# Later value products for three pairs, output weight stores a tile later, and three lower parts made by GpSimd in a stick-breaking attention kernel

## The chip, the cores and the metric

The kernel runs on one core of a Trainium2 chip. Its time is the device time of one execution in microseconds (us). Five engines work at once, each on its own list of instructions: TensorE (PE; its weight loads are listed as PEld), VectorE (DVE), ScalarE (ACT), GpSimd (POOL) and SyncE (SP). They wait for each other by semaphores, and DMA queues move data between the chip's buffers and device memory. ScalarE and SyncE both issue DMAs here (ACTq and SPq in the rows). TensorE's clock is granted by a throttle; the profile gives the granted clock as a share of full speed.

## The reference

A trunk of two layers over x (1024 tokens of width 1024, float32): first stick-breaking attention, then an HGRN2 layer. Only the first one is touched by the change. Cut to what matters:

```python
def stick_breaking_layer(h, norm_gain, w_in, q_gain, k_gain, w_out):
    u = rms_norm(h, norm_gain)
    q, k, v, gate = jnp.split(u @ w_in, 4, axis=-1)          # 8 heads of 128
    q = rms_norm(split_heads(q, 8), q_gain)
    k = rms_norm(split_heads(k, 8), k_gain)
    v = split_heads(v, 8)
    o = merge_heads(stick_breaking_attention(q, k, v))
    return (o * jax.nn.silu(gate)) @ w_out

# per head and block of 128 queries, z = q k^T * 128 ** -0.5, causal: s < t
log_beta   = log_sigmoid(z)
log_skip_j = where(causal, log_sigmoid(-z), 0)
log_skip   = cumsum(log_skip_j, reverse=True) - log_skip_j
weights    = where(causal, exp(log_beta + log_skip), 0)      # beta * product of (1 - beta)
out        = weights @ v
```

The result is added to x, and the HGRN2 layer follows with projections and recurrences of its own.

## The kernel before, in words

Each float32 matrix product is made of three TensorE products of a "hi" part (rounded) and a "lo" part (what the rounding left): hi by hi, lo by hi and hi by lo. So everything that TensorE multiplies needs two further operations first: one makes hi, one makes lo from the value and hi. In most places ScalarE makes hi and VectorE lo.

The attention layer is a chain of steps. In the step of head h, TensorE projects the q, k, v and the gate of head n = h + 1 while the attention of head h goes on between these products. A step has ten "uses" i: 0 to 7 are row tiles of 128 tokens (24 products of 384 columns: q, k and v), 8 and 9 are the two halves of the gate (24 products of 512 columns). I call all of them tiles. After each of the tiles 0 to 7 ScalarE copies the projection to a_raw (L835), VectorE sums squares of q and k (L1052), GpSimd makes the inverse norms and scales k with them (L1124 to L1136), and VectorE makes v_hi and v_lo (L1055, L1057).

The attention of a head is cut into eight order-tiles k = 0 to 7, which are query tiles of 640, 768, 896, 1024, 384, 512, 128 and 256 keys (ORDER is 4, 5, 6, 7, 2, 3, 0, 1). Each goes through these stages:

- scores k: TensorE multiplies q and k (L1205 to L1209), ScalarE takes two sigmoids (L743, L745), VectorE runs a scan over 1 - beta (L926), multiplies it in (L930) and transposes blocks of 32 (L937, "flip").
- the carry: SyncE stores the flip in device memory (L602) and reads half of it back transposed (L565); ScalarE's queue issues the other half at its stage "read k", which waits for the store.
- settle k: ScalarE rounds what came back to a_wt_hi (L774), and VectorE makes a_wt_lo (L976, "refine").
- outputs m: TensorE multiplies the weights of order-tiles 2m and 2m + 1, "pair m", with v (the a_p_o products, L28 to L30), and VectorE multiplies the result with the gate (L993).

Where these stages stand is written in tables, one for each kind of step, with entries "before" a tile's projection, "mid" (halfway through it) and "after" it. TensorE, ScalarE and VectorE all walk through the same table in their own order, so an entry's place decides what each engine does ahead of it. FIRST is the step without attention; PLAIN serves heads 0 to 5, SQUEEZED head 6, LAST head 7. In PLAIN before, settle k stands before tile k + 2 (for k = 2 and 4: in the middle of tile 4 and 6), scores k before tile k, read k in the middle of tile k + 1, outputs 0 and 1 in the middle of tiles 4 and 6, and outputs 2 and 3 after tiles 7 and 9.

In heads 1 to 4 (the "middle heads" below; a loop on the chip) the step has one more job: it splits a quarter of the output weights into hi and lo, in four halves of 128x512. SyncE loads a half, ScalarE makes hi (L278) and GpSimd lo (L286, split_half_lo) at the end of tiles 0, 1, 5 and 6, and SyncE stores both (store_half, which waits for GpSimd's part). SyncE's list for a step is carry_all: it goes through the carries k = 0 to 7 in turn, and SPLITS_AFTER tells behind which carry a half is loaded or stored. A store that waits therefore holds up the next carry.

Of the kernel before, what the change touches and what calls it, by code (L numbers as in the profile page):

```python
# [12 lines left out]
P = 128  # L13
# [3 lines left out]
TILES = SEQ // P  # L17
# [15 lines left out]
def build_trunk(nc, x, sb_norm, sb_w_in, sb_q_gain, sb_k_gain, sb_w_out,  # L33
# [9 lines left out]
    with ExitStack() as ctx:  # L43
        def sb(name, shape, dt=F32, into=ctx):
            return into.enter_context(nc.sbuf_tensor(name, shape, dt))
# [279 lines left out]
def build_attention(nc, c, small_inputs, x, gain, stage, m_in, link, w_in, w_out, ut_hi, ut_lo,  # L325
# [21 lines left out]
    FIRST = {"before": {}, "mid": {}, "after": {}}  # L347
    LATE = (4, 6)
    PLAIN = {"before": {k: ([("settle", 0, k - 2)] if k >= 2 and k not in LATE else []) +
                        ([("scores", 0, k)] if k < TILES else []) for k in range(USES)},  # L350
             "mid": {k: [("read", 0, k - 1)] +
                        ([("outputs", 0, k // 2 - 2), ("settle", 0, k - 2)] if k in LATE else [])
                     for k in range(1, TILES + 1)},
             "after": {k: [("outputs", 0, (k - 3) // 2)] for k in (7, 9)}}
    SQUEEZED = {"before": {0: [("scores", 0, 0), ("scores", 0, 1)],
# [28 lines left out]
    SPLIT_AT = [0, 1, 5, 6]  # L384
    SPLITS_AFTER = {0: ("store", 0), 1: ("store", 1), 3: ("load", 2), 4: ("load", 3), 5: ("store", 2), 6: ("store", 3)}
    TURN_AT = 5
# [4 lines left out]
    with ExitStack() as ctx:  # L391
        def sb(name, shape, dt=F32):
            return ctx.enter_context(nc.sbuf_tensor("a_" + name, shape, dt))
# [483 lines left out]
        def _(dve):  # L877
# [126 lines left out]
            def step(h, b, plan, projects):  # L1004
                n, nb = h + 1, 1 - b
                for i in range(USES):
# [33 lines left out]
                    if projects and kind == "qkv":  # L1040
                        dve.wait_ge(raw_ready, NAT * n + t + 1)

                        if t >= 2 or not known_first(n):
                            dve.wait_ge(mean_ready, NAT * n + t - 1)
                        if not (isinstance(n, int) and n < 2):
                            dve.wait_ge(o_done, PAIRS * (n - 1))
                        if t >= 1 or not known_first(n):
                            dve.wait_ge(sums_ready, 2 * (NAT * n + t))
                        for part in range(2):
                            if part == 1:  # L1050
# [3 lines left out]
                                                     sum_sq[t % 2][:, part:part + 1]).then_inc(sums_ready, 1)  # L1054
                        dve.tensor_copy(v_hi[nb][:, t, :], raw[t % 4][:, 2, :]).then_inc(v_hi_ready, 1)  # L1055
                        dve.wait_ge(v_hi_ready, NAT * n + t + 1)
                        dve.tensor_tensor(v_lo[nb][:, t, :], raw[t % 4][:, 2, :], v_hi[nb][:, t, :].bitcast(F32),  # L1057
                                          ALU.subtract).then_inc(v_ready, 1)
                    if projects and i == (5 if plan is PLAIN else 3):
                        split_lo(n, 3)  # L1060
# [21 lines left out]
        def _(pool):  # L1082
# [26 lines left out]
            def step(h, b, plan, projects):  # L1109
# [3 lines left out]
                for i in range(NAT):  # L1113
# [1351 lines left out]
```

## Time and profile before

| | |
|---|---|
| three runs | 1171.34, 1170.71 and 1173.5 us; median 1171.34 |
| profiled execution | 1173.11 us, of which the span from its first to its last instruction is 1171.4 |
| mean granted clock | 0.996 |
| attention layer | about the first 537 us |
| starts of the steps of heads 0 to 6 (first scores) | 67.1, 127.4, 190.6, 253.5, 318.4, 384.6, 444.2 us |

A row of the timeline gives the start, the duration, the engine, the line, the operation with its output and inputs, and in brackets how long the engine had been idle before it and what it waited for. A step is about 60 us long, and those of heads 1 to 4 take 3 to 6 us more than that of head 0 or 5. Durations in the rows come from one execution, whose own time is 1.8 us above the median.

### The profile page before, as it was taken

To read this page: it belongs to the slowest core of one execution; us is meant where nothing else is said; L and a number is where in the kernel's file an instruction comes from. 1 tells how busy PE (TensorE), PEld (TensorE's weight loads), DVE (VectorE), ACT (ScalarE), POOL (GpSimd) and SP (SyncE) were. 2 spreads that over 40 slices of the span, in tenths; PEclk is the share of its full clock that TensorE was granted. 3 is DMA by queue.
4 is the path that set the end of the run, shared out by engine and by line. 5 is a ranking of instruction groups with operands and counts; after the bars stand their busy time and mean duration, and the time that the engine had idled before them with its cause. 6 is when DMAs were issued, how large, how long until landed. Compare 5 with 4: busy or idle time off the path is not lost. (4 is left out here: it accounts for less than half of the span.)

```text
span 1171.4 us, 19851 instructions
## 1 busy us (share of the span) xinstructions
PE 1147.8 (98%) x7012; PEld 1052.1 (90%) x7012; DVE 830.2 (71%) x1620; ACT 418.1 (36%) x887; POOL 181.3 (15%) x360
## 2 busy tenths in 40 slices
PE   8999999999998999999999999999999999999998
PEld 7999998988898999888888989898999999999787
DVE  5668787858686886774444778888888888788421
ACT  5544454444444544552222222323232322222200
POOL 2412332323243121111003100000000000000000
PEclk9999999999998999999999999999999999999999
DMA  8243555555644431066632110314242421117441
GB/s 251 55 120 101 156 173 164 168 149 169 191 145 144 136 118 46 1 250 211 195 108 73 54 37 25 111 64 145 72 135 77 131 87 41 46 37 297 148 139 72
DMA packets 145214, 141.78 MB, mean 121 GB/s; under 512 B 19936, under 2 KB 117472, under 8 KB 145120
## 3 DMA queue, kind: packets, MB, share of 16 engines
q1 hardware_dynamic: 106336, 120.88, 31.6%
q10 hardware_dynamic: 38784, 19.67, 6.3%
q8 instruction: 56, 0.92, 0.3%
q14 instruction: 38, 0.31, 0.1%
HBM read 93.86 MB, written 46.66 MB: 120 GB/s over the span
## 5 line engine op out<-in xcount | busy, mean ns | idle before, releaser
L28 PE MATMUL p_proj<-w_qkv_hi,ut_hi 128*128 128x384 f32 x504 | 173.0, 343 | 0.4 <-DVE ut_lo L914 0.4
L30 PE MATMUL p_proj<-w_qkv_hi,ut_lo 128*128 128x384 f32 x504 | 169.1, 336 | 0.0
L29 PE MATMUL p_proj<-w_qkv_lo,ut_hi 128*128 128x384 f32 x504 | 169.0, 335 | 0.0
L28 PE MATMUL p_proj<-w_ig_hi,next_hi 128*128 128x256 f32 x512 | 145.5, 284 | 0.0
L29 PE MATMUL p_proj<-w_ig_lo,next_hi 128*128 128x256 f32 x512 | 143.1, 279 | 0.0
L30 PE MATMUL p_proj<-w_ig_hi,next_lo 128*128 128x256 f32 x512 | 143.0, 279 | 0.0
L28 PE MATMUL p_proj<-next_hi,w_qf_hi 128*128 128x512 f32 x282 | 113.2, 401 | 0.0
L926 DVE TENSOR_TENSOR_SCAN a_skip<-a_skip,a_diagonal 128x641 f32<-128x641 f32 (+3 forms) x64 | 87.9, 1373 | 33.5 <-ACT a_beta L745 28.3
L30 PE MATMUL p_proj<-next_hi,w_qf_lo 128*128 128x512 f32 x282 | 110.1, 390 | 0.0
L29 PE MATMUL p_proj<-next_lo,w_qf_hi 128*128 128x512 f32 x282 | 109.9, 390 | 0.0
L28 PEld LDWEIGHTS p_proj<-w_qkv_hi,ut_hi 128*128 128x128 f32 x504 | 95.1, 189 | 1.3 <-issue 0.6
L28 PEld LDWEIGHTS p_proj<-w_ig_hi,next_hi 128*128 128x128 f32 x512 | 96.2, 188 | 0.0
L29 PEld LDWEIGHTS p_proj<-w_ig_lo,next_hi 128*128 128x128 f32 x512 | 96.2, 188 | 0.0
L30 PEld LDWEIGHTS p_proj<-w_ig_hi,next_lo 128*128 128x128 f32 x512 | 96.0, 188 | 0.0
L29 PEld LDWEIGHTS p_proj<-w_qkv_lo,ut_hi 128*128 128x128 f32 x504 | 95.2, 189 | 0.7
L30 PEld LDWEIGHTS p_proj<-w_qkv_hi,ut_lo 128*128 128x128 f32 x504 | 94.7, 188 | 0.0
L2227 POOL TENSOR_TENSOR g_sum_eps<-g_sum_sq,head_eps 128x8 f32<-128x8 f32 x8 | 1.6, 200 | 428.7 <-ACT g_k_turned L1848 428.7
L774 ACT ACTIVATE a_wt_hi<-a_beta 128x640 fp32r<-128x640 f32 (+7 forms) x48 | 32.9, 685 | 94.4 <-issue 39.6
L1124 POOL TENSOR_TENSOR a_mean_sq<-a_sum_sq,head_eps 128x2 f32<-128x2 f32 x64 | 12.7, 198 | 337.7 <-DVE a_sum_sq L1052 337.7
L30 PEld LDWEIGHTS p_proj<-next_hi,w_qf_lo 128*128 128x128 f32 x282 | 52.9, 188 | 11.6
L29 PEld LDWEIGHTS p_proj<-next_lo,w_qf_hi 128*128 128x128 f32 x282 | 53.1, 188 | 10.0
L835 ACT ACTIVATE a_raw<-p_proj 128x384 f32<-128x384 f32 x64 | 31.4, 491 | 85.6 <-PE p_proj L30 60.0
(259 smaller groups left out, 2832.8 us busy)
## 6 DMA issues: line engine op xcount, KB each, us to landing
stage<-in_hg_w_in_dram SPq DMA_DIRECT2D x32, 512.0 KB, 4.5
stage<-in_sb_w_in_dram ACTq DMA_DIRECT2D x24, 512.0 KB, 5.4
w_out_hi_scratch<-m_in SPq DMA_DIRECT2D x32, 256.0 KB, 2.1
w_out_lo_scratch<-m_in SPq DMA_DIRECT2D x32, 256.0 KB, 2.3
m_in<-mixed_scratch SPq DMA_DIRECT2D x12, 448.0 KB, 5.7
a_gated<-in_x_dram SPq DMA_DIRECT2D x8, 512.0 KB, 3.7
m_in<-in_sb_w_out_dram SPq DMA_DIRECT2D x16, 256.0 KB, 3.5
ut_hi<-w_out_hi_scratch SPq DMA_DIRECT2D x8, 512.0 KB, 8.3
```

The lines of the kernel that those rows point to most:

```text
L28: pe.matmul(out, w_hi, m_hi, start=start, stop=False, skip_group_check=True)
L29: pe.matmul(out, w_hi, m_lo, start=False, stop=False, skip_group_check=True)
L30: return pe.matmul(out, w_lo, m_hi, start=False, stop=stop, skip_group_check=True)
L774: act.activation(slot_of(wt_hi, h, k), flipped_blocks(h, k), ACT.Copy).then_inc(wt_hi_ready, Z_UNITS[tile_of(h, k)])
L835: act.activation(raw[t % 4][:, :, :], p_proj[i % 2][:, 0:3, :], ACT.Copy).then_inc(raw_ready, 1)
L926: dve.tensor_tensor_scan(chain, chain, diagonal[:, SEQ - width:SEQ + 1][:, ::-1], 0.0, ALU.mult, ALU.add).then_inc(scan_done, 1)
L1124: pool.tensor_tensor(mean_sq[i % 2][:, :], sum_sq[i % 2][:, :], c["head_eps"][:, 0:2], ALU.add).then_inc(mean_ready, 1)
L2227: pool.tensor_tensor(sum_eps[:, :], sum_sq[:, :], c["head_eps"][:, :], ALU.add).then_inc(rms_ready, 1)
```

## The change

- The PLAIN table is written out. Outputs 1 moves from the middle of tile 6 to its end, outputs 2 from the end of tile 7 to the middle of tile 8 (the first gate half), outputs 3 from the end of tile 9 to the middle of tile 0 of the next step (also in the step of head 6). Settle 3 moves from before tile 5 to its middle, settle 4 from the middle of tile 6 to before tile 7, settles 5, 6 and 7 from before tiles 7, 8 and 9 to their middles; in 7 and 8 they stand behind the reads of order-tiles 6 and 7.
- SPLITS_AFTER: stores 0 and 1 come behind the carries 1 and 2 instead of 0 and 1. The other four entries stay.
- v_hi and v_lo are made by GpSimd, in all steps, behind the scaling of k. There v_hi is a product with a constant tile "one".
- The lower part of the gate weights (128x1024) is made by GpSimd in the PLAIN steps, at tile 5, ahead of the split of the output weights' third half.

```diff
-    PLAIN = {"before": {k: ([("settle", 0, k - 2)] if k >= 2 and k not in LATE else []) +
-                        ([("scores", 0, k)] if k < TILES else []) for k in range(USES)},
-             "mid": {k: [("read", 0, k - 1)] +
-                        ([("outputs", 0, k // 2 - 2), ("settle", 0, k - 2)] if k in LATE else [])
-                     for k in range(1, TILES + 1)},
-             "after": {k: [("outputs", 0, (k - 3) // 2)] for k in (7, 9)}}
+    PLAIN = {"before": {0: [("scores", 0, 0)],
...
+             "mid": {0: [("outputs", -1, 3)],
...
+                     5: [("read", 0, 4), ("settle", 0, 3)],
+                     6: [("read", 0, 5)],
+                     7: [("read", 0, 6), ("settle", 0, 5)],
+                     8: [("read", 0, 7), ("outputs", 0, 2), ("settle", 0, 6)],
+                     9: [("settle", 0, 7)]},
+             "after": {6: [("outputs", 0, 1)]}}
...
-    SPLITS_AFTER = {0: ("store", 0), 1: ("store", 1), 3: ("load", 2), 4: ("load", 3), 5: ("store", 2), 6: ("store", 3)}
+    SPLITS_AFTER = {1: ("store", 0), 2: ("store", 1), 3: ("load", 2), 4: ("load", 3), 5: ("store", 2), 6: ("store", 3)}
...
-                        dve.tensor_copy(v_hi[nb][:, t, :], raw[t % 4][:, 2, :]).then_inc(v_hi_ready, 1)
-                        dve.wait_ge(v_hi_ready, NAT * n + t + 1)
-                        dve.tensor_tensor(v_lo[nb][:, t, :], raw[t % 4][:, 2, :], v_hi[nb][:, t, :].bitcast(F32),
-                                          ALU.subtract).then_inc(v_ready, 1)
-                    if projects and i == (5 if plan is PLAIN else 3):
+                    if projects and plan is not PLAIN and i == 3:
                         split_lo(n, 3)
...
+                    if not (isinstance(n, int) and n < 2):
+                        pool.wait_ge(o_done, PAIRS * (n - 1))
+                    pool.tensor_tensor(v_hi[nb][:, i, :], raw[i % 4][:, 2, :], c["one"][:, 0:1].to_broadcast([P, P]),
+                                       ALU.mult).then_inc(v_hi_ready, 1)
+                    pool.wait_ge(v_hi_ready, NAT * n + i + 1)
+                    pool.tensor_tensor(v_lo[nb][:, i, :], raw[i % 4][:, 2, :], v_hi[nb][:, i, :].bitcast(F32),
+                                       ALU.subtract).then_inc(v_ready, 1)
+                    if plan is PLAIN and i == 5:
+                        pool.wait_ge(w_hi_ready[3], n + 1)
+                        pool.tensor_tensor(w_gate_lo[:, :, :], stage[3][:, :, :], w_gate_hi[:, :, :].bitcast(F32),
+                                           ALU.subtract).then_inc(w_ready[3], 1)
                     if splits_rows(h) and i in SPLIT_AT:
                         split_half_lo(pool, m_in, link, h - 1, SPLIT_AT.index(i))
```

VectorE around tile 5 of a middle head, before: the refine of order-tile 3 (1024 wide) comes first, then the scan, the product and the flip of order-tile 5 and the lower q and k.

```order
L976 TENSOR_TENSOR a_wt_lo<-a_beta,a_wt_hi 128x1024
L924 REGISTER_ALU
L926 SCALAR_TENSOR_TENSOR a_skip<-a_skip,a_diagonal 128x513
L930 TENSOR_TENSOR a_beta<-a_beta,a_skip 128x512
L937 STREAM_TRANSPOSE a_skip<-a_beta 128x4x4x32
L1027 REGISTER_ALU
L1032 TENSOR_TENSOR a_qt_lo<-a_p_turn,a_qt_hi 128x256
L1034 SCALAR_TENSOR_TENSOR a_kt_lo<-a_p_turn,qk_gain,a_kt_hi 128x256
```

The same place after. The lines of the file have moved: L989 is the refine, L939 the scan, L943 the product, L950 the flip.

```order
L937 REGISTER_ALU
L939 SCALAR_TENSOR_TENSOR a_skip<-a_skip,a_diagonal 128x513
L943 TENSOR_TENSOR a_beta<-a_beta,a_skip 128x512
L950 STREAM_TRANSPOSE a_skip<-a_beta 128x4x4x32
L1040 REGISTER_ALU
L1045 TENSOR_TENSOR a_qt_lo<-a_p_turn,a_qt_hi 128x256
L1047 SCALAR_TENSOR_TENSOR a_kt_lo<-a_p_turn,qk_gain,a_kt_hi 128x256
L989 TENSOR_TENSOR a_wt_lo<-a_beta,a_wt_hi 128x1024
```

The refine of order-tile 3 now stands behind all that VectorE does for order-tile 5 and behind the lower q and k, and directly ahead of the squares of tile 5.

ScalarE from tile 6 to tile 7 of a middle head, before: the rounding of order-tile 5's weights (128x4x128, L774) stands ahead of tile 7's scores, and read 6 (the two DMAs of 32x4x32, L565) comes after these.

```order
L774 ACTIVATE a_wt_hi<-a_beta 128x4x128
L725 REGISTER_ALU
L743 ACTIVATE a_skip<-a_p_z,a_inv_rms_1 128x256
L745 ACTIVATE a_beta<-a_p_z,a_inv_rms_1 128x256
L816 REGISTER_ALU
L823 ACTIVATE a_qt_hi<-a_p_turn 128x256
L825 ACTIVATE a_kt_hi<-a_p_turn,qk_gain 128x256
L761 REGISTER_ALU
L565 DMA a_beta<-flips_scratch 32x4x32 x2
L830 REGISTER_ALU
L834 REGISTER_ALU
L835 ACTIVATE a_raw<-p_proj 128x384
```

After, from the same place on (L787 is the rounding, L578 a read, L756 and L758 the sigmoids):

```order
L756 ACTIVATE a_skip<-a_p_z,a_inv_rms_1 128x256
L758 ACTIVATE a_beta<-a_p_z,a_inv_rms_1 128x256
L829 REGISTER_ALU
L836 ACTIVATE a_qt_hi<-a_p_turn 128x256
L838 ACTIVATE a_kt_hi<-a_p_turn,qk_gain 128x256
L774 REGISTER_ALU
L578 DMA a_beta<-flips_scratch 32x4x32 x2
L784 ISA
L787 ACTIVATE a_wt_hi<-a_beta 128x4x128
L843 REGISTER_ALU
L847 REGISTER_ALU
L848 ACTIVATE a_raw<-p_proj 128x384
```

The rounding of order-tile 5 has moved behind the sigmoids of order-tile 7, the copies of q and k, and read 6, so it comes directly ahead of the copy of tile 7 (L848).

GpSimd at tile 5 of a middle head, before: statistics, the scaling of k (L1136), then the third half of the output weights (L286).

```order
L1121 ISA
L1124 TENSOR_TENSOR a_mean_sq<-a_sum_sq,head_eps 128x2
L1126 REGISTER_ALU
L1129 TENSOR_TENSOR a_inv_rms_5<-a_mean_sq,minus_half 128x2
L1131 REGISTER_ALU
L1132 TENSOR_TENSOR a_inv_rms_5<-a_inv_rms_5,minus_one 128x1
L1136 TENSOR_TENSOR a_raw<-a_raw,a_inv_rms_5 128x128
L285 REGISTER_ALU
L286 TENSOR_TENSOR m_in<-m_in 128x512
```

After (L1144 is the scaling of k, L287 the split):

```order
L1132 TENSOR_TENSOR a_mean_sq<-a_sum_sq,head_eps 128x2
L1134 REGISTER_ALU
L1137 TENSOR_TENSOR a_inv_rms_5<-a_mean_sq,minus_half 128x2
L1139 REGISTER_ALU
L1140 TENSOR_TENSOR a_inv_rms_5<-a_inv_rms_5,minus_one 128x1
L1144 TENSOR_TENSOR a_raw<-a_raw,a_inv_rms_5 128x128
L1148 TENSOR_TENSOR a_v_hi<-a_raw,one 128x128
L1151 TENSOR_TENSOR a_v_lo<-a_raw,a_v_hi 128x128
L1154 REGISTER_ALU
L1155 TENSOR_TENSOR w_gate_lo<-stage,w_gate_hi 128x1024
L286 REGISTER_ALU
L287 TENSOR_TENSOR m_in<-m_in 128x512
```

Three operations have come between the scaling of k and the split: the values' two parts and the gate weights' lower part.

## Rows read from the trace of the kernel before

**Rows 1.** The page, parts 1 and 2: busy time by engine; granted clock in 40 slices
```profile
PE 1147.8 (98%) x7012; PEld 1052.1 (90%) x7012; DVE 830.2 (71%) x1620; ACT 418.1 (36%) x887; POOL 181.3 (15%) x360
...
PEclk9999999999998999999999999999999999999999
```

**Rows 2.** Waits of TensorE: engine, line, releaser: us in total, times, longest us
```profile
PE a_p_o L28 <- DVE a_wt_lo L976: 12.5, 10, 3.0
```

**Rows 3.** Timeline of TensorE: start us, us, engine, line, op, count, [idle before]
```profile
165.05 0.39 PE L28 MATMUL a_p_o<-a_wt_hi,a_v_hi 128*128 128x256 f32 x1 [1.14 <-DVE a_wt_lo L976]
...
189.85 0.39 PE L28 MATMUL a_p_o<-a_wt_hi,a_v_hi 128*128 128x256 f32 x1 [1.39 <-DVE a_wt_lo L976]
...
228.54 0.39 PE L28 MATMUL a_p_o<-a_wt_hi,a_v_hi 128*128 128x256 f32 x1 [1.47 <-DVE a_wt_lo L976]
...
231.45 0.39 PE L28 MATMUL p_proj<-w_qkv_hi,ut_hi 128*128 128x384 f32 x1
...
233.59 0.28 PE L1205 MATMUL a_p_z<-a_kt_hi,a_qt_hi 128*128 128x256 f32 x1
...
238.55 0.28 PE L28 MATMUL a_p_o<-a_wt_hi,a_v_hi 128*128 128x256 f32 x1
...
239.91 0.44 PE L28 MATMUL p_proj<-ut_hi,w_gate_hi 128*128 128x512 f32 x1
...
252.71 0.39 PE L28 MATMUL a_p_o<-a_wt_hi,a_v_hi 128*128 128x256 f32 x1 [1.21 <-DVE a_wt_lo L976]
...
357.85 0.58 PE L28 MATMUL a_p_o<-a_wt_hi,a_v_hi 128*128 128x256 f32 x1 [2.98 <-DVE a_wt_lo L976]
...
383.80 0.39 PE L28 MATMUL a_p_o<-a_wt_hi,a_v_hi 128*128 128x256 f32 x1 [0.33 <-DVE a_wt_lo L976]
```

**Rows 4.** Windows: PE, PEld, DVE, ACT, POOL busy (count), granted clock, DMA share, GB/s
```profile
358.00:364.00 6.00, 6.00 (x28) 6.00 (x29) 5.79 (x15) 3.14 (x7) 2.12 (x5) 0.52 0.61 206
```

**Rows 5.** Timeline of VectorE in the step of head 2
```profile
205.53 2.04 DVE L926 TENSOR_TENSOR_SCAN a_skip<-a_skip,a_diagonal 128x897 f32<-128x897 f32 x1
...
223.60 1.09 DVE L976 TENSOR_TENSOR a_wt_lo<-a_beta,a_wt_hi 128x896 fp32r<-128x896 f32 x1 [0.65 <-ACT a_wt_hi L774]
...
227.26 1.23 DVE L976 TENSOR_TENSOR a_wt_lo<-a_beta,a_wt_hi 128x1024 fp32r<-128x1024 f32 x1 [1.56 <-ACT a_wt_hi L774]
228.41 1.22 DVE L926 TENSOR_TENSOR_SCAN a_skip<-a_skip,a_diagonal 128x513 f32<-128x513 f32 x1
...
231.71 0.28 DVE L1052 CUSTOM_DVE_ANT_0 a_squares<-a_raw 128x128 f32<-128x128 f32 x1
...
237.14 0.70 DVE L976 TENSOR_TENSOR a_wt_lo<-a_beta,a_wt_hi 128x512 fp32r<-128x512 f32 x1
```

**Rows 6.** Timeline of ScalarE in the step of head 2 (ACTq issues DMAs)
```profile
227.07 0.67 ACT L743 ACTIVATE a_skip<-p_pair,a_inv_rms 128x512 f32<-128x512 f32 x1
...
235.85 0.63 ACT L774 ACTIVATE a_wt_hi<-a_beta 128x512 fp32r<-128x512 f32 x1 [0.34 <-DMA a_beta<-flips_scratch]
...
239.92 0.49 ACT L835 ACTIVATE a_raw<-p_proj 128x384 f32<-128x384 f32 x1 [1.99 <-issue]
```

**Rows 7.** Timeline of GpSimd in the step of head 2
```profile
205.65 2.12 POOL L1136 TENSOR_TENSOR a_raw<-a_raw,a_inv_rms 128x128 f32<-128x128 f32 x1
...
232.41 0.20 POOL L1124 TENSOR_TENSOR a_mean_sq<-a_sum_sq,head_eps 128x2 f32<-128x2 f32 x1 [5.51 <-DVE a_sum_sq L1052]
...
234.45 1.34 POOL L286 TENSOR_TENSOR m_in<-m_in 128x512 fp32r<-128x512 f32 x1
```

**Rows 8.** Groups by line: engine, op, shapes, count | busy us, mean ns | idle
```profile
L1136 POOL TENSOR_TENSOR a_raw<-a_raw,a_inv_rms 128x128 f32<-128x128 f32 x64 | 33.0, 515 | 0.0
...
L1057 DVE TENSOR_TENSOR a_v_lo<-a_raw,a_v_hi 128x128 fp32r<-128x128 f32 x48 | 14.1, 294 | 1.6
...
L1055 DVE CAST a_v_hi<-a_raw 128x128 fp32r<-128x128 f32 x48 | 10.7, 222 | 0.0
...
L884 DVE TENSOR_TENSOR w_gate_lo<-stage,w_gate_hi 128x1024 fp32r<-128x1024 f32 x6 | 7.4, 1239 | 0.0
```

More of the change, by code:

```diff
@@ L50, in build_trunk @@
             "minus_one": sb("minus_one", [P, 1]),
+            "one": sb("one", [P, 1]),
             "head_eps": sb("head_eps", [P, TILES]),
@@ L347, in build_attention @@
     FIRST = {"before": {}, "mid": {}, "after": {}}
-    LATE = (4, 6)
-    PLAIN = {"before": {k: ([("settle", 0, k - 2)] if k >= 2 and k not in LATE else []) +
-                        ([("scores", 0, k)] if k < TILES else []) for k in range(USES)},
-             "mid": {k: [("read", 0, k - 1)] +
-                        ([("outputs", 0, k // 2 - 2), ("settle", 0, k - 2)] if k in LATE else [])
-                     for k in range(1, TILES + 1)},
-             "after": {k: [("outputs", 0, (k - 3) // 2)] for k in (7, 9)}}
+    PLAIN = {"before": {0: [("scores", 0, 0)],
+                        1: [("scores", 0, 1)],
+                        2: [("settle", 0, 0), ("scores", 0, 2)],
+                        3: [("settle", 0, 1), ("scores", 0, 3)],
+                        4: [("scores", 0, 4)],
+                        5: [("scores", 0, 5)],
+                        6: [("scores", 0, 6)],
+                        7: [("settle", 0, 4), ("scores", 0, 7)]},
+             "mid": {0: [("outputs", -1, 3)],
+                     1: [("read", 0, 0)],
+                     2: [("read", 0, 1)],
+                     3: [("read", 0, 2)],
+                     4: [("read", 0, 3), ("outputs", 0, 0), ("settle", 0, 2)],
+                     5: [("read", 0, 4), ("settle", 0, 3)],
[4 more added lines that the diff above has]
+             "after": {6: [("outputs", 0, 1)]}}
     SQUEEZED = {"before": {0: [("scores", 0, 0), ("scores", 0, 1)],
@@ L364, in build_attention @@
                            9: [("mixed", 0, 0), ("mixed", 0, 1)]},
-                "mid": {},
+                "mid": {0: [("outputs", -1, 3)]},
                 "after": {1: [("outputs", 0, 0)],
@@ L1044, in step @@
                             dve.wait_ge(mean_ready, NAT * n + t - 1)
-                        if not (isinstance(n, int) and n < 2):
-                            dve.wait_ge(o_done, PAIRS * (n - 1))
                         if t >= 1 or not known_first(n):
@@ L1101, in _ @@
             pool.memset(c["minus_one"][:, :], -1.0)
+            pool.memset(c["one"][:, :], 1.0)
             pool.memset(c["head_eps"][:, :], RMS_EPS * P).then_inc(pool_made, 1)
```

## The prediction, made before the changed kernel was run

> **What bounds the kernel now.** I read the busy table first: TensorE is busy for 1147.8 of 1171.4 us, VectorE for 71%, GpSimd for 15% [rows 1]. An edit therefore pays only where TensorE waits or where its clock falls, and an edit that takes work from VectorE pays only through such a wait. The second view is the list of TensorE's waits: the value products (a_p_o) waited 12.5 us in 10 waits for the weights' lower part a_wt_lo, which VectorE makes [rows 2]. That is nearly all the idle time the edited part of the program has. The timeline of TensorE places these waits [rows 3]. All but two of them (0.37 and 0.19 us) lie in the four middle heads, 1 to 4, which also split the output weights. Pair 1 stands in the middle of tile 6 and waited 1.14, 1.47, 1.89 and 2.98 (the third is the remainder of the 12.5); pair 3 stands after tile 9 and waited 1.39, 1.21, 1.52 and 0.33. Pair 2, after tile 7, hardly waits: in head 2 it starts at 238.55 with no idle. The wait of 2.98 has an echo: in 358 to 364 us TensorE was busy all the time, at a granted clock of 0.52 [rows 4], that is at 1.2 instead of 2.4 GHz; at full clock that work would have taken half of it, so the fall cost 6.00 x 0.48 = 2.9 us. The waits of 1.1 to 1.9 show no such echo: of the page's 40 slices up to the end of the attention only the thirteenth, 351 to 381 us, is granted less than 9 tenths [rows 1]. In all, 12 + 2.9 us can be won here.
>
> **Pair 3, half a tile and more later.** It moves from after tile 9 into the middle of the next head's first tile. Its longest wait was 1.5, and the half tile that now comes first takes 233.59 - 231.45 = 2.14 [rows 3]. What has to be ready stays in its order but for the last settle, which now stands behind the turned q and k of tile 9; there is room for that. I take all four waits as gone: -4.5 us. If the cover were missing, they would come back, at most as they are.
>
> **Pair 1, half a tile later, with its weights later too.** I work it out in head 2. The settle of order-tile 3 (ScalarE's a_wt_hi, then VectorE's a_wt_lo, the "refine") moves behind order-tile 5's sigmoids, scan, product, flip and the lower q and k. The refine of tile 2 ends at 223.60 + 1.09 = 224.69 [rows 5]; ScalarE's sigmoids of 5 need it, so they start 0.1 later instead of at 227.07 [rows 6]. From their start to the scan's is 228.41 - 227.07 = 1.34; from there to the first squares 231.71 - 228.41 = 3.30; then the refine of 1.23 [rows 5] and 0.3 for a disturbed step on the way. It ends at 231.0; call this R. It was 228.5 before, so the edit makes the weights 2.5 late. TensorE would have come to pair 1 at 228.54 - 1.47 = 227.07; now it first does the other half of tile 6 (233.59 - 231.45 = 2.14) and has had the six products of pair 3 ahead of it (a quarter of 2.91, 0.73): 229.9. So 1.1 of the 1.47 stays, about 4.4 in four heads in place of 7.5: -3.1 us. The two other heads have nothing, as before.
>
> **Pair 2, half a gate tile later, and a new chain.** TensorE wants it at R + 2.91 (pair 1) + 4.96 (tile 7 with its scores, 233.59 to 238.55) + 2.9 (half of a gate tile: (252.71 - 1.21 - 239.91)/2 = 5.8 for one) = R + 10.8 [rows 3]. Its weights come from the settle of order-tile 5. That stood ahead of tile 7's scores; now it stands on ScalarE behind "read 6", which waits until SyncE has stored flip 6. SyncE does that behind the store of output-weight part 2, and that store waits for GpSimd's split (L286). And GpSimd gets more to do just ahead of this split. So GpSimd, which delayed nobody, is put into the path of pair 2. Its chain in a middle head: GpSimd starts its tile 5 when VectorE's squares are done, 232.41 - 231.71 = 0.7 behind R; from there to the split were 234.45 - 232.41 = 2.04 [rows 7]. GpSimd had been idle for 5.51 ahead of that, so nothing piles up from the tile before. New are the two parts of the values, taken at the 0.515 of its other 128x128 operation, 1.0 together, and the gate weights' lower part of 128x1024. No row shows GpSimd do that one: VectorE's 1.24 [rows 8] is one end, twice the split's 1.34 = 2.7 [rows 7] the other; a line through 0.515 at 128 and 1.34 at 512 columns gives 2.4, which I take since both are GpSimd's own. Then the split, 1.34: it ends at R + 7.5. Before, the split ended at 235.79; SyncE then stored flip 6, ScalarE's reads followed that, and ScalarE's next operation began at 239.92 [rows 6], 4.1 behind the split. Then settle 5 (0.63) with 0.1 to hand on, and its refine (0.70): R + 13.0. So pair 2 waits 2.2, and 9 us in four heads.
> The bounds of this: with VectorE's prices (0.5 for the values, 1.24 for the gate weights) the split ends 1.6 earlier and the wait is 0.6; if the flip's way also lands 0.6 sooner it is nothing. With one operation of GpSimd held up as the one at 205.65 was, which took 2.12 instead of 0.515 under a scan of 2.04 [rows 5, 7, 8], the wait is 3.8.
>
> That row is also where the Trainium skill speaks against the change ("SBUF — State Buffer", section "Who interferes with whom"): a VectorE operation with two inputs in SBUF and a GpSimd operation that reads SBUF exclude each other, and whoever comes second stands still for the whole of the other. The trace agrees (2.12 against 0.515). By the rule each new GpSimd operation can be held by a refine or product of VectorE, and the sum is then that of case D below; by the mean of 0.515, which has such cases in it already, it is that of A.
>
> **What I take at nothing.** VectorE loses 48 x (0.294 + 0.222) = 24.8 us of values and 6 x 1.24 = 7.4 of gate weights [rows 8], but it is 29% idle and TensorE waits for it only in the places named; the removed operations in tile 5 are behind the refine that pair 1 waits for. If they cover something, it is in the refine's favour: 0 to -1 per head. The gate weights are ready about R + 6.2 and are first wanted at R + 7.9; if GpSimd is held up by more than 1.7, the wait for them only takes the place of the one at pair 2. The values are wanted a head later. In the first step, before any attention, two more operations per tile stand on GpSimd ahead of the next tile's statistics: 0 to 0.9 in all. Stores 0 and 1 a tile later free the buffer later for loads 2 and 3, and put less between flips 0 and 1: ±1 per head at most, taken as 0. The step with head 6 gets six products in its first tile and loses them elsewhere: 0.
>
> **The sum.** -4.5 - 3.1 + 9 = +1.4. The clock fall: four waits of about 2.2 stand between the 1.9 that had no fall and the 2.98 that had one, so I expect one, as in the profiled run. The profiled execution took 1173.1 us (span 1171.4): 1173.1 + 1.4 = 1174.5. The median run (1171.3) is 1.8 faster; if it had no fall, it is 1171.3 + 1.4 + 2.9 = 1175.6. I say **1175**.
>
> **The rivals.** Differences under 0.3%, 3.5 us, can't be told from none.
> A, the forecast: the waits leave pair 3 and come back at pair 2, with one or two clock falls: 1172 to 1180. For it: the chain above runs through an engine that had no deadline. Against: five of its links are prices that no row shows in this place.
> B, on the other side: the chain is short enough. It must be 2.2 shorter than I worked out: GpSimd's new operations near VectorE's prices and the flip landing 0.6 sooner do it. For it: a tile later for every pair is the largest sure effect of the change. Then 1171.3 - 4.5 - 3.1 = 1163.7, or 1161 if pair 1 is also covered.
> C: the waits trade places without a clock fall: 1171.3 + 1.4 = 1172.7, with ±3 for the sizes.
> D: GpSimd's new operations are held up by VectorE each time. Three such operations held by 0.7 each (a refine of 512 columns [rows 5]) add 2.1 to each of four waits, 8.4, and waits of 4.3 lie above the 2.98 that brought the clock down: two more falls, 5.8. 1171.3 + 1.4 + 8.4 + 5.8 = 1187. For it: the one held operation in the rows. Against: VectorE idled in this stretch long enough for the split, which was done in 1.34. [...]
>
> **How the numbers follow.** A 0.40 (0.31 of it above 1174.8, the rest within), B 0.35 (0.34 below 1167.8), C 0.18 (within), D 0.07. Faster 0.34, same 0.28, slower 0.38. For A alone the range is 1172 to 1180; for 8 in 10, from B's 1163 to 1182, which leaves out the lower end of B and nearly all of D.
>
> **What would show it.** In the changed kernel's trace no idle time stands ahead of pair 3's products, about 1 us ahead of pair 1's (now after tile 6), and about 2 ahead of pair 2's in the middle of the first gate tile, released by a_wt_lo. In the middle heads SyncE's store of flip 6 follows GpSimd's third split within about a microsecond, and the settle of order-tile 5 follows ScalarE's read 6 at once; in heads 0 and 5, which split nothing, pair 2 waits for nothing. If pair 2 shows no idle time in heads 1 to 4, A, C and D are wrong and B holds. If GpSimd's 128x1024 takes about 1.3, the chain was priced too high; if its 128x128 operations take 1 or more, D is under way. If TensorE waits for the gate weights or for v, I have overlooked a link.

## The result, and the profile after

The changed kernel takes 1177.42 us (median of 7 runs, 1175.79 to 1179.66), the kernel before 1171.62 (7 runs, 1170.71 to 1173.5): 1.0043 times as long, interval 1.003 to 1.0056 (the quotient of the two medians is 1.005). So it is slower, inside the range and on the side that was forecast. The experiments below show, though, that most of this comes from a cause that the forecast did not have.

The profiled execution took 1178.78 us (span 1177.1). Its page first, to be read beside [rows 1]: busy time by engine and granted clock.

```profile
PE 1152.8 (98%) x7012; PEld 1055.9 (90%) x7012; DVE 810.9 (69%) x1486; ACT 417.7 (35%) x887; POOL 289.6 (25%) x495
...
PEclk9999999999899999999999999999999999999999
```

GpSimd's 181 us have become 290 and VectorE has lost only 19, though it was relieved of 40 by the sum of durations: 64 pairs of values at 0.516 and six parts of the gate weights at 1.24. (The 48 in [rows 8] are those of heads 0 to 5 alone.) And TensorE is busy 5.0 us longer with the same 7012 products: more than waits must have changed. Its waits for weights and gate, as in [rows 2]:

```profile
PE a_p_o L28 <- DVE a_wt_lo L989: 10.2, 8, 3.4
PE p_proj L28 <- DVE a_gated L1014: 2.6, 3, 1.8
```

The weights' 12.5 have become 10.2, and a wait is there that the kernel before did not have. The places, in TensorE's timeline: the first step, head 0 and then heads 1 to 4 (those of pair 1 at 229.94 and 293.52), and the start of the second layer.

```profile
43.28 0.52 PE L1195 MATMUL p_pair<-ident,a_skip 128*128 128x128 f32 x3 [1.66 <-issue]
...
179.72 0.39 PE L28 MATMUL a_p_o<-a_wt_hi,a_v_hi 128*128 128x256 f32 x1 [1.42 <-DVE a_wt_lo L989]
...
229.94 0.39 PE L28 MATMUL a_p_o<-a_wt_hi,a_v_hi 128*128 128x256 f32 x1 [0.17 <-DVE a_wt_lo L989]
...
242.21 0.39 PE L28 MATMUL a_p_o<-a_wt_hi,a_v_hi 128*128 128x256 f32 x1 [1.41 <-DVE a_wt_lo L989]
...
293.52 0.39 PE L28 MATMUL a_p_o<-a_wt_hi,a_v_hi 128*128 128x256 f32 x1 [1.25 <-DVE a_wt_lo L989]
...
307.77 0.58 PE L28 MATMUL a_p_o<-a_wt_hi,a_v_hi 128*128 128x256 f32 x1 [3.41 <-DVE a_wt_lo L989]
...
384.84 0.45 PE L28 MATMUL p_proj<-w_qkv_hi,ut_hi 128*128 128x384 f32 x1 [1.79 <-DVE a_gated L1014]
...
549.27 0.47 PE L28 MATMUL p_proj<-ut_hi,w_gate_hi 128*128 128x512 f32 x1 [0.45 <-PEq L404]
```

The last product stands in the kernel before at

```profile
547.63 0.47 PE L28 MATMUL p_proj<-ut_hi,w_gate_hi 128*128 128x512 f32 x1 [0.45 <-PEq L391]
```

So of the 5.7 us between the two spans 1.6 lie ahead of this product and 4.1 behind it, where no instruction was changed. Ahead of it: pair 3's waits are gone (-4.5); pair 1's fell from 7.9 to 2.6 (head 0 included); pair 2's rose from 0.2 to 7.6 (1.42, 1.41, 3.41 and 1.34); the gate's wait at the next head's first tile is new, 2.6; two small ones, 0.85 together, are gone; the first step is 2.3 longer once the clock fall in it (below) is taken out. That makes +1.7. How the waits fall on pairs 2 and 3 is not set by the tables alone: in the profiled execution of pad32 (below), whose attention layer has the instructions of the kernel before, pair 2 waited 2.5 us and pair 3 1.5. Clock falls cancel. Windows of the two executions (busy PE, PEld, DVE, ACT, POOL; granted clock) show one behind the wait of 3.41 and one behind that of 1.79, 6.23 x 0.46 + 5 x 0.34 = 4.6 us,

```profile
307.77:314.00 6.23, 6.22 (x22) 5.46 (x23) 1.17 (x6) 1.16 (x2) 2.25 (x6) 0.54 0.70 179
384.00:389.00 5.00, 4.16 (x16) 4.16 (x17) 4.20 (x8) 2.27 (x5) 0.00 (x0) 0.66 1.09 293
```

and before, beside the one of [rows 4] (2.9 us), one in the first step (1.7 us) that I had overlooked:

```profile
15.00:20.00 5.00, 4.82 (x19) 4.85 (x20) 3.88 (x8) 2.53 (x6) 0.74 (x2) 0.66 1.03 304
```

The new wait for the gate, in head 4 (timelines of SyncE, ScalarE and VectorE): flip 7's store and its read, the splits of the next weights, their lower parts, and only then the product with the gate that frees TensorE's bank.

```profile
371.95 0.48 SPq L615 DMA_DIRECT2D flips_scratch<-a_skip  x1
378.39 0.84 ACTq L578 DMA_DIRECT2D a_beta<-flips_scratch  x2
...
379.62 2.94 ACT L698 ACTIVATE w_qkv_hi<-stage 128x1024 fp32r<-128x1024 f32 x3
...
380.69 3.50 DVE L897 TENSOR_TENSOR w_qkv_lo<-stage,w_qkv_hi 128x1024 fp32r<-128x1024 f32 x3 [0.66 <-ACT w_qkv_hi L698]
384.11 0.68 DVE L1014 TENSOR_TENSOR a_gated<-a_gated,p_proj 128x512 f32<-128x512 f32 x1
```

The longest link is the way from the store to the read: 6.4 us (4.7 to 5.0 in heads 1 to 3), where flip 6 of this head took 2.1. The store of the fourth half is issued just ahead of flip 7's. In late_stores (below), where it comes behind, the read begins 3.8 to 4.1 after flip 7's store in the middle heads. What makes the way so long was not tested.

The chain to pair 2 in head 2, in the timelines of VectorE, GpSimd, ScalarE and SyncE, beside [rows 5 to 7]:

```profile
228.67 1.21 DVE L989 TENSOR_TENSOR a_wt_lo<-a_beta,a_wt_hi 128x1024 fp32r<-128x1024 f32 x1
...
230.51 0.20 POOL L1132 TENSOR_TENSOR a_mean_sq<-a_sum_sq,head_eps 128x2 f32<-128x2 f32 x1 [2.40 <-DVE a_sum_sq L1063]
...
232.15 0.41 POOL L1148 TENSOR_TENSOR a_v_hi<-a_raw,one 128x128 fp32r<-128x128 f32 x1
232.64 0.46 POOL L1151 TENSOR_TENSOR a_v_lo<-a_raw,a_v_hi 128x128 fp32r<-128x128 f32 x1
233.05 2.40 POOL L1155 TENSOR_TENSOR w_gate_lo<-stage,w_gate_hi 128x1024 fp32r<-128x1024 f32 x1
...
234.55 1.05 DVE L1063 CUSTOM_DVE_ANT_0 a_squares<-a_raw 128x128 f32<-128x128 f32 x1 [2.79 <-ACT a_raw L848]
...
235.41 1.33 POOL L287 TENSOR_TENSOR m_in<-m_in 128x512 fp32r<-128x512 f32 x1
235.64 1.25 DVE L1063 CUSTOM_DVE_ANT_0 a_squares<-a_raw 128x128 f32<-128x128 f32 x1
...
237.65 0.45 SPq L615 DMA_DIRECT2D flips_scratch<-a_skip  x1
...
240.79 0.63 ACT L787 ACTIVATE a_wt_hi<-a_beta 128x512 fp32r<-128x512 f32 x1 [1.50 <-issue]
...
241.46 0.69 DVE L989 TENSOR_TENSOR a_wt_lo<-a_beta,a_wt_hi 128x512 fp32r<-128x512 f32 x1 [0.38 <-ACT a_wt_hi L787]
```

R is 228.67 + 1.21 = 229.88. The split ends at 236.74 = R + 6.9 (forecast 7.5), settle 5 starts 4.05 behind it (4.1), the refine ends at R + 12.3 (13.0). But the two squares between, 1.05 and 1.25 us instead of 0.28 each, are something the forecast did not have: there GpSimd held up VectorE. All 128 of them together, in the changed kernel and then in the kernel table_stores below, which leaves GpSimd as it was (groups by line: busy us, mean ns):

```profile
L1063 DVE CUSTOM_DVE_ANT_0 a_squares<-a_raw 128x128 f32<-128x128 f32 x128 | 50.7, 396 | 22.8 <-ACT a_raw L848 20.5
```

```profile
L1064 DVE CUSTOM_DVE_ANT_0 a_squares<-a_raw 128x128 f32<-128x128 f32 x128 | 37.2, 291 | 16.0 <-ACT a_raw L847 13.7
```

Head 3, where pair 2 waited 3.41, has one thing more: there read 6 began 4.1 us after flip 6's store (301.23), in heads 1, 2 and 4 2.1 after it. Why is open.

### The profile page after: what moved, and what is told of

Same layout as the page of the kernel before. It is cut to its first block and busy times, and to the rows that moved or that the text cites. A ratio compares the mean times of both kernels' runs of the same rounds, so it can differ in the third digit from the quotient of the medians.

```text
span 1177.1 us, 19830 instructions
## 1 busy us (share of the span) xinstructions
PE 1152.8 (98%) x7012; PEld 1055.9 (90%) x7012; DVE 810.9 (69%) x1486; ACT 417.7 (35%) x887; POOL 289.6 (25%) x495
## 5 line engine op out<-in xcount | busy, mean ns | idle before, releaser
L939 DVE TENSOR_TENSOR_SCAN a_skip<-a_skip,a_diagonal 128x641 f32<-128x641 f32 (+3 forms) x64 | 88.6, 1385 | 42.1 <-ACT a_beta L758 42.1
L1132 POOL TENSOR_TENSOR a_mean_sq<-a_sum_sq,head_eps 128x2 f32<-128x2 f32 x64 | 22.8, 357 | 230.6 <-DVE a_sum_sq L1063 230.6
L787 ACT ACTIVATE a_wt_hi<-a_beta 128x640 fp32r<-128x640 f32 (+7 forms) x48 | 32.9, 685 | 104.7 <-issue 66.6
L1063 DVE CUSTOM_DVE_ANT_0 a_squares<-a_raw 128x128 f32<-128x128 f32 x128 | 50.7, 396 | 22.8 <-ACT a_raw L848 20.5
L989 DVE TENSOR_TENSOR a_wt_lo<-a_beta,a_wt_hi 128x640 fp32r<-128x640 f32 (+7 forms) x48 | 39.5, 823 | 33.0 <-ACT a_wt_hi L787 32.8
```

Of the source, the lines that this page charges most:

```text
L787: act.activation(slot_of(wt_hi, h, k), flipped_blocks(h, k), ACT.Copy).then_inc(wt_hi_ready, Z_UNITS[tile_of(h, k)])
L939: dve.tensor_tensor_scan(chain, chain, diagonal[:, SEQ - width:SEQ + 1][:, ::-1], 0.0, ALU.mult, ALU.add).then_inc(scan_done, 1)
L989: dve.tensor_tensor(slot_of(wt_lo, h, k), flipped_blocks(h, k), slot_of(wt_hi, h, k).bitcast(F32), ALU.subtract).then_inc(wt_ready, Z_UNIT ...
L1063: dve.tensor_tensor_reduce(squares[:, :], raw[t % 4][:, part, :], raw[t % 4][:, part, :], 1.0, 0.0, ALU.mult, ALU.add, sum_sq[t % 2][:, pa ...
L1132: pool.tensor_tensor(mean_sq[i % 2][:, :], sum_sq[i % 2][:, :], c["head_eps"][:, 0:2], ALU.add).then_inc(mean_ready, 1)
```

## The experiments

Each time is a median; the ratio is to the kernel before on the same chip, with its 95% interval, and need not be the quotient of two medians given here. The code is shortened: most indices are left out.

### The shift of buffers

The new constant takes a slot of 32 bytes ahead of all other buffers of the left side, w_ig among them; next and w_qf lie on the right and stay.

pad32, the kernel before and nothing else than

```diff
             "minus_one": sb("minus_one", [P, 1]),
+            "one": sb("one", [P, 1]),
```

> The kernel before with one more constant of 4 bytes per partition that nothing reads; it moves every later buffer on the left side of the on-chip memory up by 32 bytes, while next and w_qf on the right side stay. Theory 'layout': in the changed kernel's profile the second layer, whose instructions are the same, is 4.1 us longer, because the products of w_ig with next follow each other every 116 to 125 ns instead of every 113 to 114; the shift does that alone. Then this kernel takes 1171.6 + 4 = 1175.6 us (1174.5 to 1176.7), and the pitch of the w_ig products is about 120 ns. Rival 'execution': the slower pitch belongs to the execution or to what the first layer leaves behind. Then 1171.6 us within 1.5, pitch 113 to 114 where the kernel before has it.

1176.09 us, 1.0032 (1.0019 to 1.0045). The constant alone, read by nobody, costs 3.7 us (2.2 to 5.3) by this ratio; the changed kernel's 1.0043 is 5.0. The products of w_ig by groups, before, then pad32 (sum of durations in us, mean ns; the changed kernel has pad32's three values):

```profile
L28 PE MATMUL p_proj<-w_ig_hi,next_hi 128*128 128x256 f32 x512 | 145.5, 284 | 0.0
L29 PE MATMUL p_proj<-w_ig_lo,next_hi 128*128 128x256 f32 x512 | 143.1, 279 | 0.0
L30 PE MATMUL p_proj<-w_ig_hi,next_lo 128*128 128x256 f32 x512 | 143.0, 279 | 0.0
```

```profile
L28 PE MATMUL p_proj<-w_ig_hi,next_hi 128*128 128x256 f32 x512 | 146.7, 286 | 0.0
L30 PE MATMUL p_proj<-w_ig_hi,next_lo 128*128 128x256 f32 x512 | 144.6, 282 | 0.0
L29 PE MATMUL p_proj<-w_ig_lo,next_hi 128*128 128x256 f32 x512 | 144.2, 282 | 0.0
```

Each of 1536 products is 2 to 3 ns longer. The durations overlap, so the time goes by the pitch, the distance from one start to the next. My figure for it before, 113 to 114 ns, was read in one short stretch: over the whole layer most products follow each other after 117 to 119 before and after 115 to 125 in pad32, in the mean 117.7 and 120.0. For 1536 products that is 3.5 us, in line with the ratio.

after_unshifted, the changed kernel with the constant in a slot that was there:

```diff
-            "minus_one": sb("minus_one", [P, 1]),
-            "one": sb("one", [P, 1]),
+            "minus_one": sb("minus_one", [P, 2]),      # column 0: -1, column 1: 1
```

> The changed kernel, with the new constant in the second column of minus_one, so that no buffer moves. Theory 'layout': 1177.4 - 4 = 1173.4 us (1172 to 1174.5); what is left, about +1.8 over the kernel before, is the first layer's trade of waits. Rival 'execution': 1177.4 us within 1.5.

1172.05 us, 1.0002 (0.9989 to 1.0015); the w_ig rows are those of the kernel before to the digit. "Layout" holds. Everything that the change does on purpose is worth, in all, nothing that can be measured; this kernel is the base of what follows.

after_both_shifted:

```diff
+            ctx.enter_context(nc.sbuf_tensor("right_pad", [P, 8], F32, side="right"))
             next_hi = ctx.enter_context(nc.sbuf_tensor("next_hi", ...
```

> The changed kernel with 32 unused bytes on the right side as well, so that next and w_qf start at a multiple of 64 bytes like w_ig (in the kernel before all of them start 32 bytes past one). Theory 'distance': the second layer is slow when w_ig and next differ by 32 in 64 bytes; then it is fast again here: 1177.4 - 4 = 1173.4 us (1171.5 to 1174.5), w_ig products every 113 to 114 ns. Theory 'address': w_ig's own start at a multiple of 64 makes it slow; then 1177 us, 116 to 125 ns.

1174.85 us, 1.0022 (1.0011 to 1.0033): between both. Neither "distance" nor "address" explains it alone: the second layer is 1.9 us shorter than in the changed kernel, and the mean pitch of the w_ig products is 119.0 ns, between 117.7 and 120.0. Their durations don't show it: they add up to 436.0 us (pad32's to 435.5, before's to 431.6). How the start of a buffer sets the pitch stays open.

### Which part does what

table_stores and table_only, the kernel before with the new tables, with and without the later stores:

```diff
-    SPLITS_AFTER = {0: ("store", 0), 1: ("store", 1), 3: ...
+    SPLITS_AFTER = {1: ("store", 0), 2: ("store", 1), 3: ...      # table_stores only
```

> The kernel before with the new tables (PLAIN, SQUEEZED) and the later stores, and with the values and the gate weights' lower part still on VectorE; no buffer moves. Theory 'GpSimd chain': without 1.0 + 2.4 us of new work ahead of the third split, pair 2's weights come about 3 us earlier than in the changed kernel, its wait (1.3 to 3.4 there) is gone, and the waits of pair 3 and most of pair 1 too; the new wait for the gate at the next head's first tile (0.4 to 1.8) stays: 1171.6 - 12 + 2.6 + 2.6, about 1165 us (1162 to 1168). Rival 'reads': pair 2's settle is late because it stands behind read 6 and so behind flip 6's store, whatever GpSimd does: waits of 1 us or more at pair 2 remain in the four middle heads and the time is 1171 to 1174 us.

> The kernel before with the new tables alone; the stores of the output weights where they were, values and gate weights on VectorE. 'Stores count': stores 0 and 1 behind carries 0 and 1 hold up the flips 1 and 2, so the later stores brought part of the 6.9 us that table and stores won together: 1167 to 1170 us. 'Stores don't count': 1165.9 us within 1.5.

table_stores 1165.93 us, 0.9949 (0.9932 to 0.9966): pair 3 and the gate don't wait, pair 2 only once (0.21). The other five waits, 7.0 us, are pair 1's, which were to go for the most part. The gate's wait, which I had expected to stay, needs GpSimd's new work too. The weights in all:

```profile
PE a_p_o L28 <- DVE a_wt_lo L988: 7.2, 6, 3.1
```

table_only 1169.94, 0.9978 (0.9966 to 0.9989). So table and stores win 6 to 7 us, the stores 3 to 4 of them. "Stores count" is right; my zero for them was at the wrong end of its bound of 1 us per head.

gpsimd_only, the other half of the change, unshifted, on the old tables:

```diff
-                        dve.tensor_copy(v_hi, raw) ... dve.tensor_tensor(v_lo, raw, v_hi, ALU.subtract)
+                    pool.tensor_tensor(v_hi, raw, one, ALU.mult) ... pool.tensor_tensor(v_lo, raw, v_hi, ALU.subtract)
+                    if plan is PLAIN and i == 5:
+                        pool.tensor_tensor(w_gate_lo, stage[3], w_gate_hi, ALU.subtract)
```

> The kernel before with only the move of the values and of the gate weights' lower part to GpSimd; old tables, old stores, no buffer moves. Theory 'GpSimd chain': GpSimd's third split comes 3 us later, and with it flip 6 and read 6, on which pair 3 rests (settle 6 is behind it): pair 3's waits grow, 1 to 2 us in each middle head, against up to 1 us won where VectorE is relieved: 1172 to 1178 us, point 1175. Rival 'reads': the move by itself changes nothing in TensorE's waits: 1170 to 1172 us.

1191.25 us, 1.017 (1.015 to 1.0191), far beyond either: waits of 2.9 to 4.4 at pair 3 in each middle head, and clock falls with them.

```profile
PE a_p_o L28 <- DVE a_wt_lo L976: 25.9, 15, 4.4
```

The move costs 20 us on the old table and 6 on the new one; the new table is what makes it bearable.

values_on_gpsimd and gate_weights_on_gpsimd, new table and stores with one half of the move:

```diff
-                    if projects and plan is not PLAIN and i == 3:
+                    if projects and i == (5 if plan is PLAIN else 3):
                         split_lo(n, 3)    # values_on_gpsimd: VectorE again, L1155 goes
```

```diff
+                    if plan is PLAIN and i == 5:    # gate_weights_on_gpsimd, on table_stores
+                        pool.tensor_tensor(w_gate_lo, stage[3], w_gate_hi, ALU.subtract)
```

> The changed kernel without the shift of buffers and with the gate weights' lower part back on VectorE; the values stay on GpSimd. Theory 'chain': pair 2's waits (1.3 to 3.1 with 3.4 us of new work) follow the length of GpSimd's work ahead of the split; with 1.0 us of it they are gone or under 0.4: 1166 to 1168 us. Rival 'contention': the values, eight times per head, collide with VectorE's operations; the cost of the move comes mostly from them: 1170 to 1172 us.

> The kernel with the new tables and stores (1165.9 us), with only the gate weights' lower part on GpSimd. Theory 'chain': 2.4 of the 3.4 us of new work: waits of 0.3 to 0.7 at pair 2 in the middle heads, 1.2 to 3 us in all, and some of the wait for the gate: 1167 to 1170 us. Rival 'contention': the one operation per head costs nothing: 1166 us within 1.

Both medians are 2 us below the kernel without any move (table_stores), but the intervals overlap: 1163.99 us, 0.9932 (0.9914 to 0.995), and 1163.54, 0.9926 (0.9908 to 0.9943). Their waits:

```profile
PE a_p_o L28 <- DVE a_wt_lo L988: 3.0, 5, 1.2
PE p_proj L28 <- DVE a_gated L1013: 2.0, 3, 1.3
```

```profile
PE a_p_o L28 <- DVE a_wt_lo L988: 7.7, 9, 1.3
```

Pair 2 hardly waits with 1 us of new work ahead of the split and 0.9 to 1.2 with 2.4, more or less as "chain" has it (it said 0.3 to 0.7 for the second). Both times came out below its ranges, by 2 and 3.5 us: that the relieved VectorE would take from pair 1 what it did (table_stores had up to 3.1 there, these have at most 1.3) I had not expected. Neither half costs anything that shows; both together are 8 us slower than either.

### What pair 2 waits for

settle5_ahead_of_read6, on after_unshifted:

```diff
-                     7: [("read", 0, 6), ("settle", 0, 5)],
+                     7: [("settle", 0, 5), ("read", 0, 6)],
```

> The changed kernel without the shift of buffers (1172.05 us), with settle 5 ahead of read 6 in the middle of tile 7; GpSimd's work is the same. Theory 'queue order': pair 2's weights are late only because settle 5 stands on ScalarE behind read 6, which waits for flip 6's store, which stands on SyncE behind the store of the third half. Then pair 2's waits (1.42, 1.42, 3.05 and 1.34, 7.2 us) are gone, the waits for the gate (2.4) stay: 1164.8 us (1163 to 1167). Rival 'weights': order-tile 5's own carry or the refine is late because GpSimd and VectorE hold each other up; then at least half of the 7.2 stays and the time is 1168 to 1172 us.

1170.47 us, 0.998 (0.997 to 0.9991): "queue order" fails. Pair 2 still waits 1.3 in each middle head; only head 3's 3.05 went down to it. And the waits for the gate grew from 2.4 to 5.4 us: 2.5 of them stand in head 3, which had none, behind the wait that became shorter. Head 1's timelines say why pair 2 still waits:

```profile
170.03 2.41 POOL L1154 TENSOR_TENSOR w_gate_lo<-stage,w_gate_hi 128x1024 fp32r<-128x1024 f32 x1
171.59 1.00 DVE L1062 CUSTOM_DVE_ANT_0 a_squares<-a_raw 128x128 f32<-128x128 f32 x1 [2.84 <-ACT a_raw L847]
...
172.40 1.33 POOL L286 TENSOR_TENSOR m_in<-m_in 128x512 fp32r<-128x512 f32 x1
172.63 1.25 DVE L1062 CUSTOM_DVE_ANT_0 a_squares<-a_raw 128x128 f32<-128x128 f32 x1
...
176.15 0.65 ACT L786 ACTIVATE a_wt_hi<-a_beta 128x512 fp32r<-128x512 f32 x1
...
177.98 1.01 DVE L988 TENSOR_TENSOR a_wt_lo<-a_beta,a_wt_hi 128x512 fp32r<-128x512 f32 x1
...
179.04 0.39 PE L28 MATMUL a_p_o<-a_wt_hi,a_v_hi 128*128 128x256 f32 x1 [1.28 <-DVE a_wt_lo L988]
```

Settle 5 is done at 176.80, but VectorE comes to its refine only at 177.98: its squares end within 0.2 us of GpSimd's two long operations, 1.7 us late, and what follows on VectorE is late with them. The refine itself takes 1.01 instead of 0.69, beside GpSimd's split of the fourth half (177.17 to 178.43).

one_input_sums takes that hold-up away, on after_unshifted:

```diff
-                            dve.tensor_tensor_reduce(squares, raw, raw, 1.0, 0.0, mult, add, sum_sq)
+                            dve.tensor_reduce(sum_sq, raw, axis=AX.X, op=ALU.max)   # PLAIN, tile 6
```

> The changed kernel without the shift of buffers (1172.05 us); in the PLAIN steps VectorE's two sums of squares of tile 6 (two inputs, 128x128) are replaced by two maxima over one input, so the norms of row tile 6 are left out of the result. GpSimd's work, its order and its time are the same. Theory 'exclusion': in the middle heads these two operations of 0.28 us take 1.3 to 1.6 and 1.25 us because GpSimd's 128x1024 and 128x512 operations run beside them, and that 2 us on VectorE is what pair 2 waits for (the outputs of pair 1, the refine of 4, the sigmoids, the scan, the flip and the refine of 5 all follow). With one input they don't stand still: pair 2's waits of 1.4, 1.4 and 1.3 in heads 1, 2 and 4 fall below 0.4, head 3's from 3.05 to 1.8 or less, the waits for the gate stay or shrink: 1164 to 1168 us. Rival 'occupation': pair 2 waits because GpSimd's split ends late and flip 6, read 6 and settle 5 follow it; then nothing changes: 1172 us within 1.5.

1171.62 us, 1.0003 (0.9992 to 1.0013): no change, so "exclusion" by itself fails too. In head 1:

```profile
169.88 2.41 POOL L1158 TENSOR_TENSOR w_gate_lo<-stage,w_gate_hi 128x1024 fp32r<-128x1024 f32 x1
171.39 0.61 DVE L1063 TENSOR_REDUCE a_sum_sq<-a_raw 128x1 f32<-128x128 f32 x2 [2.80 <-ACT a_raw L847]
172.24 1.29 POOL L286 TENSOR_TENSOR m_in<-m_in 128x512 fp32r<-128x512 f32 x1
172.29 1.65 DVE L988 TENSOR_TENSOR a_wt_lo<-a_beta,a_wt_hi 128x384 fp32r<-128x384 f32 x1
...
177.57 0.63 ACT L786 ACTIVATE a_wt_hi<-a_beta 128x512 fp32r<-128x512 f32 x1 [2.03 <-issue]
178.23 0.69 DVE L988 TENSOR_TENSOR a_wt_lo<-a_beta,a_wt_hi 128x512 fp32r<-128x512 f32 x1 [0.95 <-ACT a_wt_hi L786]
...
178.98 0.39 PE L28 MATMUL a_p_o<-a_wt_hi,a_v_hi 128*128 128x256 f32 x1 [1.37 <-DVE a_wt_lo L988]
```

The two one-input operations run beside GpSimd's in 0.3 us each. Then the refine of order-tile 4, two inputs, takes 1.65 instead of 0.55: it now meets the split. Counted from the start of the step, VectorE is ready for the refine of 5 0.9 us sooner than in after_unshifted (49.8 against 50.7), and then waits 0.95 for settle 5, which is at 177.57 because of read 6. So two chains of nearly equal length end at pair 2, one through the queues (178.98 here) and one through VectorE (179.04 in the kernel above); taking away one leaves the other. The refine shows which came last: in after_unshifted it stood 0.4 us idle for ScalarE in heads 1, 2 and 4 and 2.0 in head 3, in settle5_ahead_of_read6 not at all. Without the 128x1024 operation on GpSimd (values_on_gpsimd) both are shorter, and pair 2's wait is 0.25 at most. Both edits in one kernel, with that operation kept, were not run.

late_stores, on after_unshifted, and combined, on values_on_gpsimd (second hunk only there):

```diff
-    SPLITS_AFTER = {..., 5: ("store", 2), 6: ("store", 3)}
+    SPLITS_AFTER = {..., 6: ("store", 2), 7: ("store", 3)}
...
+                    if plan is not FIRST:    # GpSimd's v_hi and v_lo; in FIRST VectorE makes them
```

> The changed kernel without the shift of buffers (1172.05 us), with stores 2 and 3 behind the carries 6 and 7 instead of 5 and 6; order of all engines but SyncE and GpSimd's work the same. Theory 'queue order': flips 6 and 7 don't wait for GpSimd any more; pair 2's waits (7.2 us) and the waits for the gate (2.4) are gone: 1162.4 us (1160.5 to 1165). Rival 'moved wait': the last store ends later, so the next head's halves are loaded later and ScalarE or the early flips wait for them: 1166 to 1172 us.

> New tables; stores 0 and 1 behind carries 1 and 2, stores 2 and 3 behind carries 6 and 7; values on GpSimd in all steps but the first (there on VectorE), gate weights' lower part on VectorE; no buffer moves. From the kernel with the values alone on GpSimd (1164.0 us) the later stores take away the waits for the gate (0.5, 0.3 and 1.3 us), and the first step loses its wait of 1.6 us and some of 0.15 (2.1): 1159.9 us (1158 to 1162). Rival: the later stores delay the next head's halves, or the two savings lie behind each other: 1162 to 1164 us.

late_stores 1164.98 us, 0.9934 (0.9919 to 0.9949): the waits for the gate are gone, head 3's long wait too, and 1.2 to 1.3 at pair 2 stay in each middle head, where the refine no longer waits for ScalarE (the VectorE chain). The time lies in the range of "queue order", but that pair 2's waits would go was wrong. In combined (it also keeps the values on VectorE in the first step) only these waits for weights are left:

```profile
PE a_p_o L28 <- DVE a_wt_lo L988: 3.0, 4, 1.3
```

1158.5 us (4 runs, 1158.12 to 1158.81), 0.988 (0.9865 to 0.9895): 13 us below the kernel before, 19 below the changed one's median.

## Why the prediction was right, and where it was not

- The side and the number came out, in good part by luck. The forecast's three terms for the waits, -4.5, -3.1 and +9, measured -4.5, -5.2 (with head 0) and +7.4, together -2.3 instead of +1.4. What it took at nothing added 4.0, and so the ledger above comes to +1.7.
- Pair 3: gone in all heads, as forecast.
- Pair 1: forecast 4.4 in the middle heads, measured 1.7 (0.32, 0.17, 1.25, 0). The term was mis-sized: R came 0.4 us sooner in the step and TensorE 0.6 later than worked out, and table_stores against the two halves (6.4 us in the middle heads against 1.7 and 3.1) points to VectorE's relief, which I had given at most 1 us per head and counted 0. (I also put it at 32 us in all, from the 48 tiles of [rows 8]; with all 64 it is 40.)
- Pair 2: forecast 9, measured 7.6. (Of the waits before, the 0.19 that I put outside the middle heads was pair 2's in head 1.) Place, engines and order were right, and so was GpSimd's 2.4 for the 128x1024. But the chain was one of two; the other came from the rule that I weighed, from its other side. I let GpSimd be the one that is held, in case D. Measured, GpSimd's long operations ran in 2.40 and 1.33 and VectorE stood. (GpSimd was held too, but elsewhere: 24 of its 128 new operations on the values took 1 us or more, none of those at tile 5.) The Trainium skill ("SBUF — State Buffer", section "Who interferes with whom") says both of it: a VectorE operation with one SBUF input, outside its two-port modes, doesn't contend, and the order of issue decides who stands. The rows agree: 0.3 us each with one input; with two, 1.65 for an operation that began 0.05 us behind GpSimd's. In [rows 5, 7] VectorE's scan had begun 0.12 ahead, and GpSimd stood.
- "What I take at nothing" failed three times. The first step: 2.3 us instead of 0 to 0.9. The row at 43.28 is one wait of 1.66, and the first scores stand at 67.4 to 67.7 us in every kernel with the values on GpSimd there, at 65.4 to 65.6 in those without (and with no clock fall). The stores: the later place won 3 to 4 us. The gate: I asked what waits for the gate weights, not for the gate. TensorE's first tile needs a bank that VectorE must have read; VectorE stands behind ScalarE's splits, these behind read 7, and this behind flip 7. That pair 3's products used to cover this is my reading; no run tried it alone.
- Clock falls: they cancel in the two profiled executions, and over executions they come and go (that of after_unshifted was granted full speed throughout the first layer). The 2.9 that I added for one were counted twice: I took the median run of the kernel before to have no fall, but of its 23 executions beside pad32 14 were granted 0.997 in the mean and only one 1.000, and 0.003 of 1171 us is 3.5. The changed kernel's seven runs have 0.996 to 0.999. Nor does the length of a wait tell whether a fall follows, as I had it: 1.79 had one here, 1.89 before and 3.05 in after_unshifted had none.
- The buffers' shift, 4.1 us of 5.7 in the profiled executions and 3.7 by itself in pad32, stood in no case. Without it my +1.4 for the waits lies inside what after_unshifted measured (+0.2, -1.3 to +1.8 us), and the forecast of 1175, with its clock fall, would have been 3 us too high, in the band of no change. The side was right because of what I did not see.

## What to carry to other kernels

A constant of 4 bytes moved every buffer behind it by 32 bytes, and 1536 products elsewhere followed each other 2 ns later: when code that was not touched gets slower, compare how far apart its products start, and take the shift out first. Two edits that each cost nothing can lose together when both lengthen the same stretch: try the halves. When taking away the cause of a wait changes nothing, look for a second chain of the same length, and lengthen or shorten both in one kernel.

## What was not expected of the hardware

The start of buffers counted for TensorE: three placements of the same second layer gave 621.3 us from the product at 547.63 above to the end of VectorE's last operation (before, after_unshifted), 625.4 (changed; 626.0 in pad32) and 623.5 (after_both_shifted). And a VectorE operation of 0.28 us with two inputs took up to 2.4 beside one of GpSimd's (at 424.2 us in after_unshifted), so that the squares alone cost VectorE 13.6 us more in the changed kernel, of 40 that it was relieved of.
